# A transformer-layer kernel on eight cores: queues, order and unread matmuls in its head, two sums between engines near its end

## The edit

Four things change. The first slab of x is loaded by two queues, SyncE's and ScalarE's, two of its four pieces each. The casting loads of the first three weight units are issued after the pieces 2 and 4 of the first slab and the first piece of the second (before: one after piece 4, one after the second slab's first piece, the third after its piece 4), and the first six gate/up groups go by slab, three chunks each; the second slab's sums of squares stand behind four halves and not one. TensorE runs matmuls whose result nobody reads: 16 before the sums of squares, 2 after each of three pairs, 22 behind them and 8 behind the second slab's sums. `T[0]` and `T[2]` of the last FFN are made on VectorE, after the products of `ple(2)`'s last four groups. In the last `ple` the blocks set aside are scaled in four groups rather than six, and the last two stores are SyncE's.

```diff
@@ gu_order
     if (n, w, T) == (0, 0, 0):
-        order[:4] = [(c, s) for s in range(2) for c in range(2)]
+        order[:6] = [(c, s) for s in range(2) for c in range(3)]
@@ sp_program
-        for k in range(0, 8, 2):
+        for k in (0, 4):
             sp.dma_start(out=h[0][:, k:k + 2, slab(0)], in_=x_d[0, :, k:k + 2, slab(0)]
                          ).then_inc(s_x[0][k], 16)
-            if k == 0:
-                sp.dma_start(out=gains[:, :], in_=gains_d).then_inc(s_gain, 16)
+        sp.dma_start(out=gains[:, :], in_=gains_d).then_inc(s_gain, 16)
         sp.wait_ge(s_x[0][6], 16)
...
+        for oc in (14, 15):
+            k, s = ple_order(NPASS - 1)[oc]
+            sp.wait_ge(s_plh, (NPASS - 1) * 16 + oc + 1)
+            sp.dma_start(out=out_d[NPASS - 1, :, k, slab(s)], in_=h[(NPASS - 1) % 2][:, k, slab(s)]
+                         ).then_inc(s_last, 16)
         for k in range(8):
-            sp.wait_ge(s_out[k], (NPASS + 1) * 16)
+            sp.wait_ge(s_out[k], (NPASS + 1 - (k > 5)) * 16)
+        sp.wait_ge(s_last, 32)
@@ pool_program
-                if job[1] == 2:
-                    pool_T(job[0], 1, 2)
-                    pool_T(job[0], 1, 0)
...
-                if n == NPASS - 1:
+                if n == NPASS - 1 and oc < 14:
...
+        pool.wait_ge(s_x[0][2], 16)
+        casts_until(0)
         pool.wait_ge(s_x[0][4], 16)
-        casts_until(0)
+        casts_until(1)
         pool.wait_ge(s_xs[0], 16)
-        casts_until(1)
+        casts_until(2)
         pool.wait_ge(s_xs[4], 16)
         casts_until(NSLOT - 1)
@@ pe_program
-                    if job == (0, 0) and g == 0 and e == 0:
+                    if job == (0, 0) and g == 1 and e == 1:
                         for j in range(8, 16):
                             bare_sum(0, 0, j)
+                        keep_clock(8, xn[0][:, 0, slab(0)])
...
+        def keep_clock(count, rhs):
+
+            for i in range(count):
+                pe.matmul(ps[5], lhsT=ones_bf[:, :], rhs=rhs, start=True, stop=True)
+
         def norm(n, gi):
+            pe.wait_ge(s_warm, 1)
+            keep_clock(16, wg[0][:, :])
             for j in range(8):
                 bare_sum(n, gi, j)
+                if j in (1, 3, 5):
+                    keep_clock(2, wg[0][:, :])
+            keep_clock(22, wg[0][:, :])
@@ act_program
-                    for j in share(oc - 2, 6, len(ASIDE[job])):
+                    for j in share(oc - 2, 4 if job[1] == 3 else 6, len(ASIDE[job])):
                         by_gain(job[0], job[1], ASIDE[job][j])
+        for k in (2, 6):
+            act.dma_start(out=h[0][:, k:k + 2, slab(0)], in_=x_d[0, :, k:k + 2, slab(0)]
+                          ).then_inc(s_x[0][k], 16)
         walk(ffn, project, mix, wout, ple, norm)
@@ dve_program
                     if job == (0, 0) and g == 0:
-                        for j in range(8, 16):
+                        for j in range(8, 11):
                             xn_out(0, 0, j)
-                    gate_by_tanh(first + g, acts + g, slot)
+                        weigh_gate(first + g, acts + g)
+                        for j in range(11, 16):
+                            xn_out(0, 0, j)
+                        times_up(first + g, slot)
+                    else:
+                        gate_by_tanh(first + g, acts + g, slot)
...
-                    if oc in (13, 15):
+                    if oc >= 12:
                         make_T(job[0], 1, oc - 12)
...
+        dve.memset(wg[0][:, :], 1.0).then_inc(s_warm, 1)
```

More of the change, by code:

```diff
@@ L510, in build_nc @@
     s_T = sem("T")
-    s_Tp = sem("Tp")
     s_wp = sem("wp")
@@ L522, in build_nc @@
     s_cst = sem("cst")
+    s_warm = sem("warm")
+    s_last = sem("last")
     s_xn = sem("xn")
@@ L731, in by_rstd @@
                                op=ALU.mult).then_inc(s_xp, 1)
[L733 to L745, removed]
         def row_sums(f):
@@ L852, in ple @@
                                    ).then_inc(s_out[k], 16)
-                elif s == 1:
+                elif n < NPASS - 1 and s == 1:
                     pool.wait_ge(s_plh, pool_wait)
                     pool.dma_start(out=out_d[n, :, k, :], in_=h[n % 2][:, k, :]).then_inc(s_out[k], 16)
+        pool.wait_ge(s_x[0][2], 16)
+        casts_until(0)
         pool.wait_ge(s_x[0][4], 16)
-        casts_until(0)
+        casts_until(1)
         pool.wait_ge(s_xs[0], 16)
-        casts_until(1)
+        casts_until(2)
         pool.wait_ge(s_xs[4], 16)
@@ L972, in wino @@
                 fresh = T == 0 and g < 2
-                T_split = (n, w) == (NPASS - 1, 1)
                 if p == P4 and g == nch_of(T) - 1:
@@ L992, in wino @@
                     if fresh:
-                        pe.wait_ge(s_T, t + (1 if T_split else 2))
+                        pe.wait_ge(s_T, t + 2)
                     for k in range(4):
@@ L998, in wino @@
                     b = take(kd, s_u0, i + 1)
-                    if fresh and T_split:
-                        pe.wait_ge(s_Tp, 1)
-                    elif fresh:
+                    if fresh:
                         pe.wait_ge(s_T, t + 3)
@@ L1013, in wino @@
                     if fresh:
-                        pe.wait_ge(s_T, t + (2 if T_split else 4))
+                        pe.wait_ge(s_T, t + 4)
                     for k in range(4):
@@ L1511, in make_T @@
                 dve.tensor_tensor(out=T_all[:, 0], in0=B12, in1=B11, op=ALU.subtract).then_inc(s_T, 1)
[L1512 to L1517, removed]
+            if j == 1:
                 dve.wait_ge(s_T, t + 1)
@@ L1523, in make_T @@
             if j == 3:
-                dve.wait_ge(s_T, t + (1 if (n, w) == (NPASS - 1, 1) else 2))
+                dve.wait_ge(s_T, t + 2)
                 dve.tensor_tensor(out=T_all[:, 3], in0=B21, in1=T_all[:, 1],
@@ L1587, in gate_by_tanh, with weigh_gate @@
         def gate_by_tanh(i, a, slot):
+            weigh_gate(i, a)
+            times_up(i, slot)
+        def weigh_gate(i, a):
             s = i % 2
@@ L1593, in gate_by_tanh, with times_up @@
                                      op0=ALU.add, op1=ALU.mult).then_inc(s_wg, 1)
+        def times_up(i, slot):
+            s = i % 2
             dve.wait_ge(s_gu, 2 * i + 2)
```

## The program it belongs to

```python
h += 0.5 * swiglu(rms_norm(h, ffn1_norm), ffn1_w_gu, ffn1_w_down)      # D_FF = 2816
u  = rms_norm(h, mix_norm)
qa, ka, va, qb, kb, vb = split(u @ w_in)
yA = chunk_attention(norm(qa), norm(ka), va, 8 chunks back, relative bias)
yB = chunk_attention(norm(qb), norm(kb), vb, 2 chunks back, ALiBi, sinks)
h += (sigmoid(u@w_gate[a]) * (yA @ w_proj_a) + sigmoid(u@w_gate[b]) * (yB @ w_proj_b)) @ w_out
h += 0.5 * swiglu(rms_norm(h, ffn2_norm), ffn2_w_gu, ffn2_w_down)
h += sigmoid(rms_norm(h, ple_norm) @ w_ple_gate) * (p @ w_ple_proj)
```

## Where the time went without the edit

| | |
|---|---|
| time, median of 3 (lowest, highest) | 3030.38 us (2859.33, 3265.86) |
| the profiled execution's own time | 2841.48 us |
| its span, slowest core (all cores) | 2840.4 us (2837.9 to 2840.4) |
| TensorE busy | 2788.2 us, 98% |
| VectorE / ScalarE / GpSimd busy | 1573.9 / 1318.9 / 552.2 us |
| TensorE's share of the chain that ended last | 94% |
| L928, gate/up matmuls 128x512 | 2929 in 670.8 us |
| x from HBM, SyncE queue, 512 KB | 11.3 us from issue to landing (median of 16) |

### One profiled run, no edit

How to read it: one execution, slowest core, us unless ns; L and a number is a source line. 1 busy time by engine, 2 the same in 40 slices (tenths; PEclk the granted TensorE clock), 3 DMA queues, 4 the chain that set the end, 5 groups by cost and what they waited for, 6 DMA issues and landing times.

```text
span 2840.4 us, 49294 instructions; the slowest of 8 cores (2837.9 to 2840.4 us)
## 1 busy us (share of the span) xinstructions
PE 2788.2 (98%) x14060; PEld 1270.8 (45%) x14332; DVE 1573.9 (55%) x2562; ACT 1318.9 (46%) x2126; POOL 552.2 (19%) x506
## 2 busy tenths in 40 slices
PE   7999999999999999999999999999999999998999
PEld 3444454444544444444445444444444444443444
DVE  3446646664566566665663545566565355547456
ACT  3122366742766553443347665353335666433234
POOL 0012100332031331420010032141010123232002
PEclk9999999999999999999999999999999999999999
DMA  9973633365285766344442112634443211225443
GB/s 206 246 163 104 179 97 112 114 147 134 60 206 140 175 164 187 134 148 134 149 134 82 60 60 68 203 115 136 143 147 99 73 65 55 75 75 179 139 143 112
DMA packets 101485, 366.57 MB, mean 129 GB/s; under 512 B 11760, under 2 KB 11760, under 8 KB 100976
## 3 DMA queue, kind: packets, MB, share of 16 engines
q1 hardware_dynamic: 79360, 284.22, 30.3%
q0 software_dynamic: 21872, 79.18, 14.4%
HBM read 325.61 MB, written 91.75 MB: 147 GB/s over the span
## 4 chain that ended last, share of the span: by engine, by line
PE 94%; issue 2%; ACT 1%; DVE 1%; DMA 1%; POOL 0%; SPq 0%; ACTq 0%; DVEq 0%; POOLq 0%
PE ps L928 23%; PE ps L950 19%; PE ps L1130 7%; PE ps L1046 6%; PE ps L1153 4%; PE ps L1138 3%; PE ps L1172 3%; PE ps L1021 2%; PE ps L995 2%; PE ps L1004 2%; PE ps L1009 2%; PE ps L1016 2%; PE ps L1058 2%; PE ps L981 2%; PE ps L988 2%; PE ps L1072 2%
## 5 line engine op out<-in xcount | busy, mean ns | idle before, releaser
L928 PE MATMUL ps<-sb_xn,sb_ring 128*128 128x512 bf16 x2929 | 670.8, 381 | 11.8 <-DVE sb_xn L1480 4.3
L950 PE MATMUL ps<-sb_act,sb_ring 128*128 128x512 bf16 x2464 | 556.8, 379 | 5.8 <-issue 3.0
L928 PEld LDWEIGHTS ps<-sb_xn,sb_ring 128*128 128x128 bf16 x3008 | 283.2, 98 | 359.1 <-issue 39.3
L1643 DVE SCALAR_TENSOR_TENSOR sb_h<-ps,sb_h 128x512 f32<-128x512 f32 x384 | 261.3, 689 | 249.7 <-PE ps L950 246.0
L950 PEld LDWEIGHTS ps<-sb_act,sb_ring 128*128 128x128 bf16 x2532 | 242.0, 98 | 295.1 <-issue 11.2
L720 POOL TENSOR_TENSOR sb_rstd<-sb_rstd,sb_P 128x512 f32<-128x512 f32 x144 | 189.7, 1328 | 620.4 <-ACT sb_P L1227 618.1
L1416 ACT ACTIVATE sb_P<-ps 128x1024 bf16<-128x1024 f32 (+1 forms) x208 | 207.4, 997 | 215.2 <-PE ps L1072 211.8
L1130 PE MATMUL ps<-sb_xn,sb_ring 128*128 128x512 bf16 x1005 | 230.4, 379 | 1.1
L1046 PE MATMUL ps<-sb_xn,sb_ring 128*128 128x512 bf16 x816 | 194.4, 379 | 0.8
L1480 DVE SCALAR_TENSOR_TENSOR sb_xn<-sb_h,sb_gains,sb_rstd 128x512 bf16<-128x512 f32 x231 | 177.1, 792 | 28.7 <-ACT sb_rstd L1248 28.7
L1724 DVE SCALAR_TENSOR_TENSOR sb_tt<-sb_th,ps 128x512 f32<-128x512 f32 x128 | 87.6, 687 | 154.2 <-PE ps L1138 134.2
(11 more groups left out here) (124 smaller groups left out, 3919.5 us busy)
## 6 DMA issues: line engine op xcount, KB each, us to landing
sb_ring<-wb SPq DMA_DIRECT2D x379, 512.0 KB, 3.9
wb<-sb_ring SPq DMA_DIRECT2D x143, 512.0 KB, 5.9
sb_ring<-w POOLq DMA_DIRECT2D x99, 512.0 KB, 8.1
out<-sb_h POOLq DMA_DIRECT2D x24, 512.0 KB, 4.0
sb_h<-x SPq DMA_DIRECT2D x16, 512.0 KB, 11.3
sb_h<-x POOLq DMA_DIRECT2D x16, 512.0 KB, 6.9
out<-sb_h POOLq DMA_DIRECT2D x16, 256.0 KB, 2.3
sb_ring<-p POOLq DMA_DIRECT2D x4, 512.0 KB, 5.9
```

The costliest lines, as they stand in the source:

```text
L928: mm = pe.matmul(b, lhsT=r[:, e, k, :], rhs=xn[n % 2][:, k, slab(s)], start=(k == 0), stop=(k == 7))
L950: mm = pe.matmul(b, lhsT=r[:, m % 2, c, :], rhs=act_b[:, 2 * c + s, :], start=(c == 0), stop=(c == nch - 1), skip_group_check=(d < ahead))
L1643: dve.scalar_tensor_tensor(out=h[n % 2][:, m, slab(s)], in0=ps[banks[d % len(banks)]], scalar=0.25 if plain else 0.5, in1=h[n % 2][:, m, s ...
```

## Timing with the edit

About level: a run takes 0.32% less time than it did.

| | before | after |
|---|---|---|
| first measurement, median (lowest, highest) | 2929.71 us of 6 runs (2859.33, 3265.86) | 2847.85 us of 6 runs (2844.45, 2852.24) |
| ratio, comparable runs | | 0.9968, 95% interval 0.9954 to 0.9982 |
| profiled execution's own time | 2841.48 us | 2852.24 us |
| second, later measurement, median of comparable runs | 2842.39 us of 21 runs | 2834.46 us of 7 runs, ratio 0.9972 (0.9962 to 0.9983) |

In some executions of either kernel a whole die runs at a lower granted clock and takes longer; the ratios, and every median from the second measurement on, are of the comparable runs without these. The two lowest runs of before in the first measurement stood at 2859.33 and 2860.24 us. The change makes the kernel 0.3% faster, about 8 us: 7.9 us between the medians of the second measurement; the first's interval is 5 to 13 us.

The account below looks back on a forecast made before the run. TensorE, busy 98% of the span, was taken as the bound; head 3 us, third pass's ple 5 and last ple 1 summed to 9 us of 2841, giving 2832 to 2850; stated: 2846 us, range 2826 to 3035.

Parts of the forecast that it names:

- The mechanism: Whole kernel: TensorE is busy 98% of the span; only gaps and slow-clock matmuls can be won, and three are touched.
- The time stated: Whole kernel: 2846 us predicted, range 2826 to 3035, with chance 0.94 of a time within 2%.
- the sum: Whole kernel: the net gains at three places add up to 9 us of 2841, 0.3%.
- The head, forecast 3 us: Kernel's start: 24 more matmuls fill 5.5 us idle, less x coming 3 to 5 us later; net 3, between 0 and 6.
- two more weight units ahead of it: Head: weight units moved ahead on busy DMA engines bring the last piece of x's second slab 3 to 5 us later.
- The slow clock in the head, forecast 2 us: Head: 42 matmuls at 0.28 us each against 0.23 contain some 2.3 us of slow clock; about 2 may go.
- the 22 unread matmuls: Head: they fit in the time VectorE needs for the first normed block, if the clock is up.
- The third pass's ple, forecast 5 us: Third pass's ple: without GpSimd's sums TensorE's 5.84 us wait and about 1.5 us of slow clock go; net 5 us.
- the returns: Start of the next FFN: VectorE's two added sums of 1.22 us each give back about 2 us.
- the 1.5 us of slow clock: Third pass's ple: slow-clock time of about 1.5 us after TensorE's 5.84 us wait goes along with that wait.
- The last ple, forecast 1 us: Last ple: the 1.16 us wait goes, and SyncE's last store may save a few tenths; 1 us won.
- The way to a slower kernel: Head: second slab's last piece or a weight unit comes 12 us later; time some 5 us longer, 2846 us when profiled.

## Afterwards

### Why the prediction was right and wrong

The change does three things: it reorders the head, it moves two sums from GpSimd to VectorE in the third pass's ple (the layer's last stage), and it trims the last ple. The mechanism held: three gaps of TensorE, one at each of these places, carry the whole gain, which is 7.5 us of span (2838.9 to 2831.4 us, means of eight cores) and 0.28% of time (2842.39 to 2834.46 us). The stretches of 1878 us and 323 us between the gaps did not change. The largest part of the gain is the third pass's ple: with the two sums moved to VectorE alone, the kernel was 0.12% faster and that stage 3.3 us shorter.

- **The time stated did not follow from the sum.** This is the step that failed. The prediction added up 9 us won, 0.3%, and took them from the profiled execution (2841.48 us) and from the lowest run (2859.33 us). That gave 2832 to 2850 us, and 2846 us was stated. But it stood beside a median before of 3030.38 us, and so also states a drop of 184 us that nothing in the profile supports and that its own 0.94 for "within 2%" denies: it never said which level of before the 9 us are to be taken from. The runs showed that 3030 us is no property of the code: in the later measurement the same kernel's runs went from 2840.81 to 3336.86 us, 21 of 32 of them at or below 2845.07, and the change moved their median by 7.9 us. That 2847.85 us was measured, 2 us from the number stated, is luck: 2846 us is neither of the two levels less 9 us (2832 and 2850), but a number between them.
- **The head, forecast 3 us, gave 2.1** (1.6 with the head changed alone). The step was: 24 more matmuls ahead of the wait for the second slab of x, 5.5 us, and 2 us of slow clock, less 3 to 5 us by which x comes later. Both sides were too large. With the new order the first matmul of the w_in stage comes 306.2 us after the second slab's rstd (the factor of its norm) in all five later runs that have it; with the old order it was 309.6 to 310.0. So the work taken out from behind the rstd is worth 3.4 to 3.8 us, not 7.5. The traces point to VectorE, which now sets the pace there: its eight normed blocks with a half gate between take some 6 us, and TensorE waits 0.3 us at a time for them; no run made VectorE faster there to show it. And the rstd itself came 1.7 us later, not 3 to 5.
- **What delayed the second slab.** The prediction blamed two more weight units ahead of it. In the traces only one unit moved ahead of it (issued at 12.1 us instead of 20.2; the third at 22.3 instead of 24.0), and with the units issued as before the slab's last piece was no earlier (its squares began at 28.1 us, against 27.1). Taking the first slab back to one queue brought the first rstd 1.0 us and the second 0.65 us earlier. The cause of the other 1.1 us is open. Two queues did not bring the first slab sooner, they let its pieces come together: ScalarE's first square began at 9.6 us with two queues, at 7.2 with one and at 6.8 before, while the last piece landed at 11.8, 12.0 and 11.6 us. The Trainium skill, DMA: Bandwidth & Descriptors, section "Issuing engines are not separate DMA queues", says that DMAs issued by different engines run on the same 16 DMA engines and that issuing from several saves the sequencer's time alone; the traces agree, the four issues were done 1.0 us earlier, and the first landing came 2.4 us later. The early weights themselves pay: issued as before, TensorE waited 4.64 us for the first unit and the time was 2839.49 instead of 2834.46 us.
- **The slow clock in the head, forecast 2 us.** It went, and was worth about half of that or less: without the 52 unread matmuls the first 32 gate/up matmuls took 12.19 us (0.38 each instead of 0.22), most of it while x was still landing, and the first w_in matmul came 1.1 us later; the medians, 2834.95 and 2834.46 us, do not tell the two apart. That the 22 unread matmuls fit in the time VectorE needs for the first normed block was wrong: they held TensorE until 20.97 us, some 2.3 us after that block was written. It cost nothing that shows, as gate/up behind them soon waits for the later blocks, 0.3 us at a time.
- **The third pass's ple, forecast 5 us, gave 3.5.** The wait of 5.84 us went, as forecast. A VectorE operation of 0.74 us had lasted 4.53 us beside GpSimd's sum of 4.49 us, and the one before it, at most 0.98 us alone, 4.28 us beside the other sum of 4.06 us, which the prediction did not name. This is what the Trainium skill, SBUF — State Buffer, section "SBUF: two separate sides", describes: VectorE with two inputs in SBUF and GpSimd take a shared port pair as an exclusive lock for a whole instruction. The trace agrees: GpSimd's sum began first both times, and VectorE's operation ended 0.55 us after it. The failed terms are the returns: the waits at the next FFN's start grew from 0.9 us (mean of the cores) to 4.2 us (3.2 and 1.0), 3.3 us where 2 were forecast, and most of the 1.5 us of slow clock did not go: eight matmuls behind the new wait ran at 1.2 GHz (1.87 and 1.89 us for four instead of 1.03).
- **The last ple, forecast 1 us, gave 1.9.** 1.5 us in the stage, 0.4 at the end. The wait of 1.16 us went (2.09 us on one core of eight). No slow clock went with it: the four matmuls behind it had taken 1.02 us, full speed. That SyncE's stores give the 0.4 us was not tried by itself.
- **The way to a slower kernel**, x or a weight unit 12 us late, did not come. A slower ending seemed to come in the first profile, 2852.24 against 2841.48 us, through something the prediction did not name: one die at 0.992 of the clock. It is no part of the change, as its repetition had 0.999 on both dies.

### What to carry to other kernels

Cut the span at landmarks that both kernels share and compare stage by stage on every core: gains of 2 to 4 us in 2840 were read so to about half a microsecond, where the times needed dozens of runs and two profiles' ends misled by 18 us. When work is moved out from behind a wait, ask who sets the pace there once it is gone: of 7.5 us moved in the head only 3.4 to 3.8 us came back, with TensorE then waiting for VectorE's blocks. And a wait that is shortened by moving its cause to another engine comes back in part where that engine is next needed, with the slow clock that follows a wait.

### What the runs showed of the hardware

- In all six executions of the changed kernel in the first measurement one die ran at a mean clock of 0.991 to 0.996 and the other at 0.997 to 0.999, 8 to 16 us apart at their slowest cores; on core 0 of the profiled one, nine stretches of 100 us between 600 and 2100 us had 0.97 to 1.00. None of the six later profiles, on two chips, shows such a difference.
- GpSimd's sums of 4.06 and 4.49 us each held a VectorE operation that read two SBUF tiles until 0.55 us after their end.
- TensorE's clock fell behind a wait of 3.2 us (four matmuls 1.87 us, granted clock 0.93 from 2574 to 2598 us, in the repeated changed kernel), but not behind one of 1.0 us (1.02 us for four).
- How long it then stays low differs between cores and executions of like kernels: from w_out to the last gate/up product it took 226.8 to 228.5 us with the waits of 3.2 and 0.9 to 1.0 us unchanged. Differences under 1 us in a single trace of this stage say nothing.
